# The tail of an encoder layer: the first short tile normalised in the down stage and first through the tail, the other one last

## The chip, the cores and the metric

The kernel runs on one core of a Trainium2 chip. A core has five engines that run their own instruction lists and wait for each other on semaphores: TensorE (PE in the profile, with its weight loads as PEld), VectorE (DVE), ScalarE (ACT), GpSimd (POOL) and SyncE (SP), which starts DMA transfers. The metric is the device time of one execution in microseconds (us). Three runs of the kernel before are shown; a measurement of this kernel tells a change from none at about 0.2%, or 4.6 us.

## The reference, cut to what matters

There are 768 tokens of width 1024: 512 of one request and 256 of another. The layer ends with these steps.

```
def peer(xn, wq, subkeys, u, v):              # xn = rms_norm(x, norm_ffn)
    ...                                       # idx, g: 128 experts of 16384 for each token, and weights
    a = einsum('td,tkd->tk', xb, u[ib])
    act = gelu(a) * gb
    return einsum('tk,tkd->td', act, v[ib])
...
x = x + peer(rms_norm(x, norm_ffn), ...)
gate = sigmoid(rms_norm(x, norm_ple) @ ple_w_gate)
x = x + (p @ ple_w_proj) * gate
return rms_norm(x, norm_final)
```

## The kernel before

The tokens lie in six tiles of 128 rows: tiles 0 to 3 are the long request (A), tiles 4 and 5 the short one (B). `X[:, t]` holds tile t in fp32.

**Down stage.** For tiles 0 to 3 the expert step is done densely: 128 blocks of 128 experts each are multiplied with all four tiles' activations in PE line 1108 and summed over all blocks in the eight PSUM banks, two banks for each tile. A block n needs the high and low bf16 halves of its 128 value rows (ACT line 1468 `cast_v`, DVE line 1988 `split_v`) and of the activations (DVE 1978 `weigh`, ACT 1473 `cast_product`, DVE 1983 `split_product`). After each block PE raises `dn_done`; `cast_v(n + 4)` waits until block n - 4 is through.

**Rows.** For tiles 4 and 5 the chosen value rows are fetched one by one. POOL gathers one row for each of the 128 tokens from HBM (line 730, 512 KB) into one of four buffers, and DVE adds it, times its coefficient, to X (line 1879, a "row" step, 128x1024). There are 128 row steps for tile 4 and 128 for tile 5, in that order; POOL may refill a buffer once its row has been added (`row_used`). Of the 256, 12 run in the stage before, 213 beside the blocks of the down stage (`DOWN_PLAN`, up to block 125; the last of tile 4 at block 68), and the last 31, all of tile 5, in the tail (`TAIL_SHARE`).

**Tail.** DVE waits for `dn_done` of all 128 blocks and adds the sums to X (line 2005, two instructions for each of four tiles; `x_done` counts tiles). Then each tile goes through:

- a norm: ACT squares X and sums (1148), DVE makes the mean and its reciprocal (1519, 1520), ACT takes the root (1139), DVE scales X by it and the gain into `hn2` (1537; two places), PE transposes that in two halves of four 128x128 blocks into PSUM banks 0 and 1 (787), and ACT copies each half into `hT_all` (1184);
- two groups on PE (`contract`, line 793), one for each half of the 1024 columns: eight matmuls with the gate's weight and two with the projection's, all fp32 (the trace shows 20 records for a group). They alternate between PSUM banks 2, 3 and 4, 5. ACT takes the sigmoid (1490), DVE multiplies (2014) and adds to X (2016, raises `pp_used`). Group g may start when `pp_used` has reached g - 1;
- a final norm: the same square, mean and root, and a scaling into `yt` (again line 1537), from where SP writes the tile out (679).

PE takes all four transposes of tiles 0 to 3 (`pleA`), eight groups (four tiles for one column half, then four for the other), the transposes of tiles 4 and 5 (`pleB`), and four groups. DVE does five row steps after each of the first five groups, then four and two; ACT waits for the last row before it squares tile 4. The final norm of tiles 0 to 3 (`finA`) lies after group 7, that of tiles 4 and 5 (`finB`) at the end.

The order on every engine is written out by hand; nothing is scheduled by a program.

Of the kernel before, what the change touches and what calls it, by code (L numbers as in the profile page):

```python
# [21 lines left out]
ALU = mybir.AluOpType  # L22
# [6 lines left out]
P = 128  # L29
D = 1024  # L30
DC = D // P
NT = 6
# [37 lines left out]
NORMS = ("mixB", "mixA", "ffnB", "ffnA", "pleA", "pleB", "finA", "finB")  # L70
NORM_TILES = {"mixB": 2, "mixA": 4, "ffnB": 2, "ffnA": 4, "pleA": 4, "pleB": 2, "finA": 4, "finB": 2}
# [134 lines left out]
TAIL_SHARE = (5, 5, 5, 5, 5, 4, 2, 0)  # L206
TAIL_ROWS = sum(TAIL_SHARE)
LAST_ROWS = LEFT[len(LEFT) - TAIL_ROWS:]
TAIL_PLAN = [take(LAST_ROWS, n) for n in TAIL_SHARE]
# [4 lines left out]
def hymba_layer(nc, x_a, x_b, pT_a, pT_b, norm_mix, w_in, gate_w, gate_b, conv_w, lambda_qk, attn_gain,  # L214
# [3 lines left out]
    with ctx:  # L218
# [120 lines left out]
        hn2 = view(HT_AT, 2, D)  # L339
        junk2 = view(HT_AT + 2 * D, D)  # L340
# [193 lines left out]
        def _(sp):  # L534
# [140 lines left out]
            for t in range(NT):  # L675
                sp.wait_ge(y_ready, t + 1)
                dst = y_a if t < 4 else y_b
                r = (t if t < 4 else t - 4) * P
                sp.dma_start(dst[r:r + P, :], yt[:, t % 4]).then_inc(y_out[t // 4], 16)
# [97 lines left out]
        def _(pe):  # L777
            def norm_transposes(k, tiles, out_of):
                for i, t in enumerate(tiles):
# [321 lines left out]
            for n in range(NK):  # L1101
# [9 lines left out]
                mm.then_inc(dn_done, 1)  # L1111


            pe.wait_ge(x_done, 3)
            for k, tiles in (("pleA", range(4)), ("pleB", range(4, NT))):
                norm_transposes(k, tiles, hn2)
                pe.wait_ge(N["hT"], norms_before(k, "hT") + 2 * len(tiles))
                pe.wait_ge(ple_ready, 48)
                for i in range(2):
                    n = 2 * PER_SEQ + i  # L1120
                    wait_block(n)
                    for t in tiles:
# [9 lines left out]
        def _(act):  # L1132
            a = nc.scalar

            def norm(k, tiles, scratch, loaded=0, ready=None):
                def root(i):
                    act.wait_ge(N["var"], norms_before(k, "var") + i + 1)
                    c = slice(tiles[i], tiles[i] + 1)
                    a.activation(rstd[:, c], var[:, c], ACT.Sqrt).then_inc(N["rstd"], 1)
# [40 lines left out]
            def norm_copies(k, n, into, first=0):  # L1180
                for i in range(2 * n):
# [266 lines left out]
            act.wait_ge(N["hT"], norms_before("pleA", "hT"))  # L1448
# [57 lines left out]
        def _(dve):  # L1506
# [15 lines left out]
            def scaled(k, tiles, i, gain, loads, into):  # L1522
                t = tiles[i]
                dve.wait_ge(N["rstd"], norms_before(k, "rstd") + i + 1)
                if i == 0 and k in ("finA", "finB"):
# [3 lines left out]
                if k == "pleB":  # L1529
                    dve.wait_ge(N["trans"], norms_before("pleA", "trans") + 2 * (i + 3))  # L1530
                elif k == "finB":
                    dve.wait_ge(y_out[0], 16 * 4)
                elif k != "finA" and i >= 2:
# [3 lines left out]
                v.scalar_tensor_tensor(into[:, t % 4 if k in ("finA", "finB") else i % 2], X[:, t], rstd[:, t:t + 1], gain,  # L1537
                                       ALU.mult, ALU.mult).then_inc(y_ready if k in ("finA", "finB") else N["hn"], 1)
# [462 lines left out]
            dve.wait_ge(dn_done, NK)  # L2001
            for t in range(ND):
                for half in range(2):
# [4 lines left out]
            def gated(lo, hi, first, count):  # L2008
                for g in range(lo, hi):
                    i, t = (g - 2 * first) // count, first + (g - 2 * first) % count  # L2010
# [6 lines left out]
                    if first == 0:  # L2017
# [56 lines left out]
```

## Time and profile before

| | |
|---|---|
| three runs | 2319.96, 2321.6, 2322.71 us (median 2321.6) |
| profiled execution | 2323.34 us, its span 2321.6 us |
| PE busy | 2134.7 us (92%) |
| DVE busy | 1862.1 us (80%) |
| ACT busy, POOL busy | 838.8 us (36%), 770.3 us (33%) |
| chain that ended last | DVE 39%, PE 38%, DMA 13% |
| matmuls of the down stage (line 1108) | 665.9 us busy |
| TensorE clock granted, mean | 0.964 of full speed |

The span runs from the first to the last instruction of the profiled execution; its own time has 1.74 us beside it. The shares of busy time are means over stages with different limits, so the tail has to be read by itself, from the views below. All times within the trace count from the start of the span.

### The profile page before, as it was taken

What the parts mean: (1) busy time and instruction counts of PE and PEld (TensorE: products, weight loads), DVE (VectorE), ACT (ScalarE), POOL (GpSimd) and SP (SyncE); (2) the same over time, 40 slices, a digit from 0 to 9 for tenths busy, and PEclk for the clock granted to TensorE, in tenths of its full rate; (3) what the DMA queues carried; (4) which work ended last, traced back from release to release, by engine and by line L of the source; (5) the groups of instructions that cost most, each with busy time, mean ns of one, the idle gap of its engine ahead of it and who ended that gap; (6) DMA issues with size and microseconds to landing.
All of it is one profiled execution on the core that took longest, in us unless ns stands there. A gap on an engine that the chain in (4) does not pass through costs nothing.

```text
span 2321.6 us, 28831 instructions
## 1 busy us (share of the span) xinstructions
PE 2134.7 (92%) x10744; PEld 1074.8 (46%) x10744; DVE 1862.1 (80%) x3479; ACT 838.8 (36%) x1245; POOL 770.3 (33%) x601
## 2 busy tenths in 40 slices
PE   6777998988897999899999999789999999999897
PEld 5345744545453455454454454334444444444443
DVE  6765595688679799999999978688999888888373
ACT  6444213244223344444444444332232333223203
POOL 0000103223232033333433445445445444455150
PEclk9888999998899999999999999989999999999998
DMA  8754525554696478878888899999999999998271
GB/s 304 290 184 136 219 95 186 182 194 143 228 328 205 163 255 317 320 286 321 291 282 313 314 384 356 382 385 366 367 387 389 390 389 387 381 370 327 95 237 62
DMA packets 241260, 650.68 MB, mean 280 GB/s; under 512 B 19040, under 2 KB 93152, under 8 KB 226656
## 3 DMA queue, kind: packets, MB, share of 16 engines
q1 hardware_dynamic: 136976, 302.76, 36.2%
q0 software_dynamic: 74240, 269.52, 31.9%
q10 hardware_dynamic: 29904, 76.56, 8.4%
q8 instruction: 86, 1.41, 0.2%
q14 instruction: 54, 0.44, 0.1%
HBM read 546.00 MB, written 102.76 MB: 279 GB/s over the span
## 4 chain that ended last, share of the span: by engine, by line
DVE 39%; PE 38%; DMA 13%; issue 5%; ACT 3%; POOL 3%; DVEq 0%; ACTq 0%; SPq 0%; POOLq 0%
PE ps L1108 24%; DVE arena L1864 8%; PE ps L811 7%; DMA arena<-peer_u,pk 6%; DMA arena<-peer_v,pk 5%; DVE arena L1754 4%; DVE arena L1956 3%; DVE arena L1951 3%; POOL arena L730 2%; PE ps L793 2%; DVE pk L1786 2%; DVE pk L1783 2%; DVE arena L1596 2%; DVE pk L1785 1%; DVE arena L1784 1%
## 5 line engine op out<-in xcount | busy, mean ns | idle before, releaser
L1064 PE MATMUL ps<-arena 128*128 128x512 bf16 x3072 | 683.9, 383 | 23.5 <-DVE arena L1754 18.1
L1108 PE MATMUL ps<-arena 128*128 128x512 bf16 x3072 | 665.9, 380 | 16.7 <-DVE arena L1983 16.7
L730 POOL DMA_INDIRECT arena<-peer_u,pk x256 | 370.3, 1447 | 746.1 <-DVE pk L1864 563.7
L730 POOL DMA_INDIRECT arena<-peer_v,pk x256 | 368.2, 1438 | 427.3 <-DVE arena L1879 396.6
L1108 PEld LDWEIGHTS ps<-arena 128*128 128x128 bf16 x3072 | 300.9, 98 | 381.7 <-issue 19.9
L1064 PEld LDWEIGHTS ps<-arena 128*128 128x128 bf16 x3072 | 299.7, 98 | 379.4 <-DVE arena L1754 26.2
L811 PE MATMUL ps<-arena 128*128 128x512 bf16 (+1 forms) x2160 | 438.8, 360 | 10.9 <-ACT arena L1197 3.1
L1879 DVE SCALAR_TENSOR_TENSOR arena<-arena,pk 128x1024 f32<-128x1024 f32 x256 | 328.4, 1283 | 78.8 <-DMA arena<-peer_v,pk 69.9
L1864 DVE CUSTOM_DVE_ANT_0 arena<-arena 128x1024 f32<-128x1024 f32 x256 | 306.5, 1218 | 75.7 <-DMA arena<-peer_u,pk 75.0
L811 PEld LDWEIGHTS ps<-arena 128*128 128x128 bf16 x2160 | 214.6, 100 | 211.8 <-issue 32.2
L1468 ACT ACTIVATE arena<-arena 128x1024 bf16<-128x1024 f32 x128 | 134.6, 1054 | 430.0 <-PE ps L1108 237.8
L1430 ACT ACTIVATE arena<-ps 128x512 f32<-128x512 f32 x128 | 76.4, 597 | 328.7 <-PE ps L1064 291.7
L1754 DVE TENSOR_TENSOR arena<-arena 128x1024 bf16<-128x1024 f32 x128 | 156.0, 1220 | 8.2 <-ACT arena L1358 8.1
L1988 DVE TENSOR_TENSOR arena<-arena 128x1024 bf16<-128x1024 f32 x128 | 155.8, 1219 | 0.0
L1358 ACT ACTIVATE arena<-arena 128x1024 bf16<-128x1024 f32 x128 | 135.5, 1060 | 35.7 <-ACT arena L1430 25.1
L1441 ACT ACTIVATE arena<-ps 128x512 f32<-128x512 f32 x128 | 125.9, 1089 | 44.8 <-PE ps L1076 42.0
L793 PE MATMUL ps<-arena 128*128 128x512 f32 (+1 forms) x400 | 127.5, 474 | 1.4 <-ACT arena L1184 1.4
L1983 DVE TENSOR_TENSOR arena<-arena 128x512 bf16<-128x512 f32 x128 | 87.9, 687 | 23.7 <-ACT arena L1473 22.2
L793 PEld LDWEIGHTS ps<-arena 128*128 128x128 f32 x400 | 67.5, 199 | 58.5 <-issue 56.4
L1978 DVE TENSOR_TENSOR arena<-arena 128x512 f32<-128x512 f32 x128 | 87.5, 685 | 0.0
L1076 PE MATMUL ps<-arena 128*128 128x128 bf16 x1024 | 71.6, 222 | 16.5 <-DVE arena L1956 16.5
L1473 ACT ACTIVATE arena<-arena 128x512 bf16<-128x512 f32 x128 | 78.5, 614 | 20.9 <-DVE arena L1978 20.8
(181 smaller groups left out, 1642.9 us busy)
## 6 DMA issues: line engine op xcount, KB each, us to landing
arena<-uT SPq DMA_DIRECT2D x128, 512.0 KB, 5.5
arena<-peer_v SPq DMA_DIRECT2D x64, 1024.0 KB, 15.7
scr_gelu<-arena ACTq DMA_DIRECT2D x128, 256.0 KB, 5.2
scr_gates<-arena ACTq DMA_DIRECT2D x16, 2048.0 KB, 11.8
arena<-scr_gelu SPq DMA_DIRECT2D x64, 512.0 KB, 11.2
arena<-scr_gates SPq DMA_DIRECT2D x32, 1024.0 KB, 16.0
scr_w<-arena SPq DMA_DIRECT2D x13, 2048.0 KB, 11.9
arena<-scr_w SPq DMA_DIRECT2D x13, 2048.0 KB, 10.0
```

The source lines that it names most:

```text
L730: g.indirect_dma_start(out=u_rows[place], out_offset=None, in_=peer_u if r < NS * NSLOT else peer_v, in_offset=bass.IndirectOffsetOnAxis(a ...
L793: mm = nc.tensor.matmul(out, lhs(c), rhs(c), start=(c == 0), stop=(c == n - 1))
L811: mm = nc.tensor.matmul(out, lhs(a, c), rhs(b, c), start=(c == 0 and a + b == 0), stop=(c == DC - 1 and a == 1))
L1064: mm = nc.tensor.matmul(ps[:, n % 2, :], w[n % 4][:, c, :], x[:, c, :], start=(c == 0 and w is uh and x is xh), stop=(c == DC - 1 and w is ...
L1108: mm = nc.tensor.matmul(ps[:, 2 * t + half, :], abf[b][:, pa, k, t * P:(t + 1) * P], vbf[b][:, pv, k, half * 512:half * 512 + 512], start= ...
L1358: a.activation(uh[n % 4], uf[:, n % 4].rearrange("p (c n) -> p c n", c=DC), ACT.Copy).then_inc(uh_done, 1)
L1441: ins = a.activation(gst[p % 2][:, :, at:at + 4].rearrange("p k t -> p t k"), ps[:, 2 + 2 * (u % 2) + b, :].rearrange("p (t k) -> p t k", ...
L1468: a.activation(vbf[b][:, 0, k], vf[b][:, k], ACT.Copy).then_inc(vh_done, 1)
L1754: v.tensor_tensor(ul[n % 4], x, uh[n % 4], ALU.subtract).then_inc(u_split, 1)
L1864: v.tensor_tensor_reduce(x, x, xn[:, i], 1.0, 0.0, ALU.mult, ALU.add, dots[:, i, k:k + 1]).then_inc(row_used, 1)
L1879: v.scalar_tensor_tensor(x, u_rows[place], coef[:, i, k:k + 1], x, ALU.mult, ALU.add).then_inc(row_used, 1)
L1988: v.tensor_tensor(vbf[b][:, 1, k], vf[b][:, k], vbf[b][:, 0, k], ALU.subtract).then_inc(vl_done, 1)
```

## The change

- `NORMS`, `PLE_GROUPS`, `LAST_TILES`: the tail's groups run in the order tile 4 (both halves), tiles 0 to 3 (first half, then second), tile 5 (both halves). The norms are `ple4` (tile 4 alone), `pleA`, `ple5`, `fin` (tiles 4, 0, 1, 2, 3) and `fin5`.
- The norm of tile 4 before the gate lies in the down stage: ACT squares at block 122, DVE makes the mean at block 124, ACT takes the root at block 125, and DVE scales at block 127 into a buffer of its own, `hn4`.
- PE raises `dn_done` in the last block once for each tile, and DVE adds each tile's sums when that tile's count is there.
- Eight rows of tile 5 (`SUM_PLAN`) lie on DVE between the last block and the first sums; 23 stay in the tail (3 after group 1, then 4 after each of groups 2 to 6).
- PE's transposes are spread: tile 4 ahead of group 0, tiles 0 and 1 after group 0, tiles 2 and 3 after group 1, tile 5 after group 8.
- ACT's and DVE's lists follow that order, and the tiles are written out in the order of `LAST_TILES`.

```
+PLE_GROUPS = [(4, 0), (4, 1)] + [(t, i) for i in range(2) for t in range(4)] + [(5, 0), (5, 1)]
+LAST_TILES = (4, 0, 1, 2, 3, 5)
...
-TAIL_SHARE = (5, 5, 5, 5, 5, 4, 2, 0)
-TAIL_ROWS = sum(TAIL_SHARE)
+SUM_ROWS = 8
+TAIL_SHARE = (0, 3, 4, 4, 4, 4, 4, 0)
+TAIL_ROWS = SUM_ROWS + sum(TAIL_SHARE)
...
+        hn4 = view(AV_AT + 2048, 1, D)
...
@@ PE
-                mm.then_inc(dn_done, 1)
+                    if n == NK - 1:
+                        mm.then_inc(dn_done, 1)
+                if n < NK - 1:
+                    mm.then_inc(dn_done, 1)
...
+            def ple_group(g):
+                t, i = PLE_GROUPS[g]
+                k = {0: "ple4", 2: "pleA", 10: "ple5"}.get(g)
+                if k:
+                    pe.wait_ge(N["hT"], norms_before(k, "hT") + 2 * NORM_TILES[k])
...
+            pe.wait_ge(x_done, 1)
+            norm_transposes("ple4", range(1), hn4)
             pe.wait_ge(x_done, 3)
+            pe.wait_ge(ple_ready, 48)
+            ple_group(0)
+            norm_transposes("pleA", range(2), hn2)
+            ple_group(1)
+            norm_transposes("pleA", range(2, 4), hn2)
+            for g in range(2, 9):
+                ple_group(g)
+            norm_transposes("ple5", range(1), hn2)
+            for g in range(9, 12):
+                ple_group(g)
...
@@ ACT, at block n of the down stage
+                if n == NK - 6:
+                    act.wait_ge(row_used, NS * NSLOT + NSLOT)
+                    act.wait_ge(vl_done, NK - GRP)
+                    a.activation(hn4[:, 0], X[:, 4], ACT.Square, accum_out=ssq[:, 4:5]).then_inc(N["ssq"], 1)
+                elif n == NK - 3:
+                    root_of("ple4", (4,), 0)
...
@@ ACT, tail
+            norm_copies("ple4", 1, hT_all, 4)
             norm("pleA", range(4), junk2, ready=(x_done, 1, 1))
-            norm_copies("pleA", 4, hT_all)
-            gates_of(0, 7)
-            act.wait_ge(row_used, 2 * NS * NSLOT)
-            norm("pleB", range(4, NT), junk2)
-            gates_of(7, 8)
-            norm_copies("pleB", 2, hT_all, 4)
-            act.wait_ge(pp_used, 8)
-            norm("finA", range(4), junk2)
-            gates_of(8, 12)
-            norm("finB", range(4, NT), junk2, ready=(pp_used, 11, 1))
+            gates_of(0, 1)
+            norm_copies("pleA", 2, hT_all)
+            gates_of(1, 2)
+            norm_copies("pleA", 4, hT_all, lo=2)
+            gates_of(2, 8)
+            norm("ple5", (5,), junk2, ready=(row_used, 2 * NS * NSLOT, 0))
+            gates_of(8, 9)
+            norm_copies("ple5", 1, hT_all, 5)
+            gates_of(9, 10)
+            norm("fin", LAST_TILES[:5], junk2, ready=(pp_used, 6, 1))
+            gates_of(10, 12)
+            norm("fin5", (5,), junk2, ready=(pp_used, 12, 1))
...
@@ DVE, at block n of the down stage, and after it
-            dve.wait_ge(dn_done, NK)
+                if n == NK - 4:
+                    variance("ple4", (4,), 0)
+                elif n == NK - 1:
+                    scaled("ple4", (4,), 0, wbc2, 4, hn4)
+            background(SUM_PLAN)
             for t in range(ND):
+                dve.wait_ge(dn_done, NK + t)
                 for half in range(2):
                     x = X[:, t, half * 512:half * 512 + 512]
                     ins = v.tensor_tensor(x, ps[:, 2 * t + half, :], x, ALU.add)
                 ins.then_inc(x_done, 1)
...
             norm("pleA", range(4), wbc2, 4, hn2)
-            gated(0, 7, 0, 4)
-            dve.wait_ge(row_used, 2 * NS * NSLOT)
-            norm("pleB", range(4, NT), wbc2, 4, hn2)
-            gated(7, 8, 0, 4)
-            norm("finA", range(4), wbc3, 1, yt)
-            gated(8, 12, 4, 2)
-            norm("finB", range(4, NT), wbc3, 1, yt)
+            gated(0, 2)
+            background(TAIL_PLAN[1])
+            gated(2, 8)
+            norm("ple5", (5,), wbc2, 4, hn2)
+            gated(8, 9)
+            gated(9, 10)
+            norm("fin", LAST_TILES[:5], wbc3, 1, yt)
+            gated(10, 12)
+            norm("fin5", (5,), wbc3, 1, yt)
```

The order of PE's instructions from the last matmul of the down stage (line 1108) on, before: 787 are the transposes (eight for a tile), 793 the matmuls of the groups (ten for a group).

```order
L1108 MATMUL ps<-arena 128x512 x3072
L787 MATMUL ps<-ident,arena 128x128 x32
L793 MATMUL ps<-arena 128x512 x80
L787 MATMUL ps<-ident,arena 128x128 x16
L793 MATMUL ps<-arena 128x512 x40
```

The same stretch of PE now, where the lines are 1113, 792 and 798:

```order
L1113 MATMUL ps<-arena 128x512 x3072
L792 MATMUL ps<-ident,arena 128x128 x8
L798 MATMUL ps<-arena 128x512 x10
L792 MATMUL ps<-ident,arena 128x128 x16
L798 MATMUL ps<-arena 128x512 x10
L792 MATMUL ps<-ident,arena 128x128 x16
L798 MATMUL ps<-arena 128x512 x70
L792 MATMUL ps<-ident,arena 128x128 x8
L798 MATMUL ps<-arena 128x512 x30
```

The 48 transposes and the 120 matmuls are as many as before; one tile's transposes come ahead of the first group, and the others stand between groups.

DVE at the end of the down stage, before: 1978 is `weigh`, 1983 `split_product`, 1879 a row, 2005 the sums, 1519 and 1520 a norm's mean and reciprocal.

```order
L1978 TENSOR_TENSOR arena<-arena 128x512
L1983 TENSOR_TENSOR arena<-arena 128x512
L1879 SCALAR_TENSOR_TENSOR arena<-arena,pk 128x1024 x2
L1983 TENSOR_TENSOR arena<-arena 128x512 x2
L2005 TENSOR_TENSOR arena<-ps,arena 128x512 x8
```

The same place of DVE now (lines 2013, 2018, 1914, 2045, 1551 and 1552; 1572 is the scaling of a norm):

```order
L1551 TENSOR_SCALAR small<-small 128x1
L1552 RECIPROCAL small<-small 128x1
L2013 TENSOR_TENSOR arena<-arena 128x512
L2018 TENSOR_TENSOR arena<-arena 128x512
L1914 SCALAR_TENSOR_TENSOR arena<-arena,pk 128x1024 x2
L2018 TENSOR_TENSOR arena<-arena 128x512 x2
L1572 SCALAR_TENSOR_TENSOR arena<-arena,small 128x1024
L1914 SCALAR_TENSOR_TENSOR arena<-arena,pk 128x1024 x8
L2045 TENSOR_TENSOR arena<-ps,arena 128x512 x8
```

The mean and the scaling of tile 4 stand inside the down stage, and eight rows between its last split and the sums.

ACT at the same place, before: 1473 is `cast_product`, 1148 a square, 1139 a root with the load of its table.

```order
L1468 ACTIVATE arena<-arena 128x1024
L1473 ACTIVATE arena<-arena 128x512 x5
L1148 ACTIVATE arena,small<-arena 128x1024 x2
L1139 ACT_TABLE_LOAD
L1139 ACTIVATE small<-small 128x1
```

ACT there now (1510 is the square of tile 4, 1491 `cast_v`, 1496 `cast_product`, 1158 a root, 1207 a copy of a transposed half, 1171 a square):

```order
L1510 ACTIVATE arena,small<-arena 128x1024
L1491 ACTIVATE arena<-arena 128x1024
L1496 ACTIVATE arena<-arena 128x512 x3
L1158 ACT_TABLE_LOAD
L1158 ACTIVATE small<-small 128x1
L1496 ACTIVATE arena<-arena 128x512 x2
L1207 ACTIVATE arena<-ps 128x4x128 x2
L1171 ACTIVATE arena,small<-arena 128x1024 x2
```

The square and the root of tile 4 stand among the last casts, and the squares of tiles 0 to 3 behind the two copies of tile 4's transposed halves.

## Rows read from the trace of the kernel before

**Rows 1.** Windows: stretch, length, busy PE, PEld, DVE, ACT, POOL; clock, DMA share, GB/s

```profile
2100.00:2110.00 10.00, 10.00 (x48) 4.58 (x47) 9.40 (x12) 3.15 (x4) 6.12 (x5) 1.00 1.04 399
...
2162.00:2167.00 5.00, 5.00 (x25) 2.29 (x24) 0.00 (x0) 0.00 (x0) 0.00 (x0) 1.00 0.94 369
...
2183.30:2197.60 14.30, 5.86 (x32) 4.71 (x32) 10.80 (x20) 10.74 (x22) 0.00 (x0) 0.76 0.00 1
2197.60:2266.60 69.00, 68.93 (x160) 30.32 (x160) 48.39 (x45) 5.46 (x8) 32.79 (x27) 1.00 0.60 206
2266.60:2276.60 10.00, 3.84 (x17) 3.09 (x17) 4.63 (x9) 8.22 (x14) 0.00 (x0) 0.66 0.00 1
2276.60:2311.20 34.60, 34.58 (x80) 15.09 (x80) 10.09 (x18) 9.19 (x17) 0.00 (x0) 1.00 0.15 61
```

**Rows 2.** Timeline of DVE: start, length, instructions, and the idle time before them

```profile
2155.36 1.29 DVE L1983 TENSOR_TENSOR arena<-arena 128x512 bf16<-128x512 f32 x2
2183.29 4.88 DVE L2005 TENSOR_TENSOR arena<-ps,arena 128x512 f32<-128x512 f32 x8 [26.64 <-PE ps L1108]
...
2208.48 5.45 DVE L1879 SCALAR_TENSOR_TENSOR arena<-arena,pk 128x1024 f32<-128x1024 f32 x4
...
2264.11 2.72 DVE L1879 SCALAR_TENSOR_TENSOR arena<-arena,pk 128x1024 f32<-128x1024 f32 x2
...
2315.99 2.48 DVE L1537 SCALAR_TENSOR_TENSOR arena<-arena,small 128x1024 f32<-128x1024 f32 x2 [1.16 <-ACT small L1139]
```

**Rows 3.** Timeline of PE after the down stage

```profile
2197.63 68.93 PE L793 MATMUL ps<-arena 128*128 128x512 f32 x160 [0.71 <-ACT arena L1184]
2272.07 3.82 PE L787 MATMUL ps<-ident,arena 128*128 128x128 f32 x16 [5.51 <-DVE arena L1537]
2276.58 34.60 PE L793 MATMUL ps<-arena 128*128 128x512 f32 x80 [0.69 <-ACT arena L1184]
```

**Rows 4.** Timeline of ACT: two casts in the down stage, first and last of `finA`

```profile
2121.13 1.06 ACT L1468 ACTIVATE arena<-arena 128x1024 bf16<-128x1024 f32 x1 [3.54 <-PE ps L1108]
...
2141.85 1.06 ACT L1468 ACTIVATE arena<-arena 128x1024 bf16<-128x1024 f32 x1 [3.54 <-PE ps L1108]
...
2276.42 1.05 ACT L1148 ACTIVATE arena<-arena 128x1024 f32<-128x1024 f32 x1
...
2283.54 1.28 ACT L1490 ACT_TABLE_LOAD   x1
```

**Rows 5.** The chain that ended last, after the sums: start, length, piece

```profile
2192.55 1.10 PE ps L787 x4
...
2193.68 0.61 ACT arena L1184
...
2194.42 0.64 PE ps L787 x4
...
2195.82 0.64 PE ps L787 x4
```

**Rows 6.** Timeline of POOL: the last four gathers of the down stage, first and last

```profile
2150.54 1.93 POOL L730 DMA_INDIRECT arena<-peer_v,pk  x1 [1.25 <-DVE arena L1879]
...
2156.57 0.94 POOL L730 DMA_INDIRECT arena<-peer_v,pk  x1 [0.30 <-issue]
```

**Rows 7.** DMA issues of 2100 to 2157: median us from issue to landing

```profile
arena<-peer_v,pk POOLq DMA_INDIRECT x21, 8.1
```

**Rows 8.** Line 730 in 2207 to 2267: us from issue to landing

```profile
DMA to landing us min/median/max: 4.3/5.4/6.5
```

**Rows 9.** DMA issues of 2100 to 2322: the last of SP's four loads

```profile
arena<-norm_final SPq DMA_DIRECT2D x1, 512.0 KB, 12.1
```

**Rows 10.** Windows in the first transposes after the sums (columns as in rows 1)

```profile
2190.10:2191.30 1.20, 1.18 (x6) 1.20 (x7) 1.20 (x2) 0.93 (x3) 0.00 (x0) 0.50 0.00 0
...
2193.60:2194.40 0.80, 0.63 (x5) 0.40 (x4) 0.07 (x1) 0.72 (x2) 0.00 (x0) 0.86 0.00 0
2194.40:2195.10 0.70, 0.68 (x6) 0.59 (x7) 0.70 (x1) 0.48 (x2) 0.00 (x0) 1.00 0.00 0
```

More of the change, by code:

```diff
@@ L205 @@
 UP_PLAN, LEFT = plan_up(LEFT)
-TAIL_SHARE = (5, 5, 5, 5, 5, 4, 2, 0)
-TAIL_ROWS = sum(TAIL_SHARE)
+SUM_ROWS = 8
+TAIL_SHARE = (0, 3, 4, 4, 4, 4, 4, 0)
+TAIL_ROWS = SUM_ROWS + sum(TAIL_SHARE)
 LAST_ROWS = LEFT[len(LEFT) - TAIL_ROWS:]
+SUM_PLAN = take(LAST_ROWS, SUM_ROWS)
 TAIL_PLAN = [take(LAST_ROWS, n) for n in TAIL_SHARE]
@@ L674, in _ @@
             sp.dma_start(wbc3, row_of(norm_final)).then_inc(fin_ready, 16)
-            for t in range(NT):
-                sp.wait_ge(y_ready, t + 1)
+            for k, t in enumerate(LAST_TILES):
+                sp.wait_ge(y_ready, k + 1)
                 dst = y_a if t < 4 else y_b
                 r = (t if t < 4 else t - 4) * P
-                sp.dma_start(dst[r:r + P, :], yt[:, t % 4]).then_inc(y_out[t // 4], 16)
+                sp.dma_start(dst[r:r + P, :], yt[:, k % 4]).then_inc(y_out[t // 4], 16)
             sp.wait_ge(y_out[0], 16 * 4)
@@ L778, in norm_transposes @@
             def norm_transposes(k, tiles, out_of):
-                for i, t in enumerate(tiles):
+                for i in tiles:
                     pe.wait_ge(N["hn"], norms_before(k, "hn") + i + 1)
@@ new lines, in _ @@
+                if n < NK - 1:
[5 more added lines that the diff above has]
+                    pe.wait_ge(N["hT"], norms_before(k, "hT") + 2 * NORM_TILES[k])
+                n = 2 * PER_SEQ + i
+                if g < 2:
+                    wait_block(n)
+                else:
+                    pe.wait_ge(pp_used, g - 1)
+                contract(ps[:, 2 + 2 * (g % 2), :], lambda c: hT_all[:, c, t * P:(t + 1) * P], lambda c: W[:, n % 2, c, :])
+                contract(ps[:, 3 + 2 * (g % 2), :], lambda c: pT[:, c, t * P:(t + 1) * P],
+                         lambda c: wp[:, c, 512 * i:512 * i + 512], 2).then_inc(pg_done, 1)
@@ L1178, in cast_w, with norm_copies @@
                     ins.then_inc(w_hi, 1)
-            def norm_copies(k, n, into, first=0):
-                for i in range(2 * n):
+            def norm_copies(k, n, into, first=0, lo=0):
+                for i in range(2 * lo, 2 * n):
                     t, half = first + i // 2, i % 2
@@ L1524, in scaled @@
                 dve.wait_ge(N["rstd"], norms_before(k, "rstd") + i + 1)
-                if i == 0 and k in ("finA", "finB"):
+                if i == 0 and k in ("fin", "fin5"):
                     dve.wait_ge(fin_ready, 16)
@@ L1528, in scaled @@
                     dve.wait_ge(wbc_ready, 16 * loads)
-                if k == "pleB":
-                    dve.wait_ge(N["trans"], norms_before("pleA", "trans") + 2 * (i + 3))
-                elif k == "finB":
+                if k == "ple5":
+                    dve.wait_ge(N["trans"], norms_before("pleA", "trans") + 2 * 3)
+                elif k == "fin" and i == 4:
+                    dve.wait_ge(y_out[1], 16)
+                elif k == "fin5":
                     dve.wait_ge(y_out[0], 16 * 4)
-                elif k != "finA" and i >= 2:
+                elif k != "fin" and i >= 2:
                     dve.wait_ge(N["trans"], norms_before(k, "trans") + 2 * (i - 1))
@@ L1536, in scaled @@
                     dve.wait_ge(N["trans"], norms_before("mixB", "trans") + 2 * (i + 1))
-                v.scalar_tensor_tensor(into[:, t % 4 if k in ("finA", "finB") else i % 2], X[:, t], rstd[:, t:t + 1], gain,
-                                       ALU.mult, ALU.mult).then_inc(y_ready if k in ("finA", "finB") else N["hn"], 1)
+                place = LAST_TILES.index(t) % 4 if k in ("fin", "fin5") else i % 2
+                v.scalar_tensor_tensor(into[:, place], X[:, t], rstd[:, t:t + 1], gain,
+                                       ALU.mult, ALU.mult).then_inc(y_ready if k in ("fin", "fin5") else N["hn"], 1)
             def low_parts(k, i):
@@ L2006, in _, with gated @@
                 ins.then_inc(x_done, 1)
-            def gated(lo, hi, first, count):
+            def gated(lo, hi):
                 for g in range(lo, hi):
-                    i, t = (g - 2 * first) // count, first + (g - 2 * first) % count
+                    t, i = PLE_GROUPS[g]
                     dve.wait_ge(pg_sig, g + 1)
```

30 lines of the change are left out of this document (9 added, 21 removed).

## The prediction

> **What bounds the kernel now.** I read the stretches first [rows 1]. Until 2183.3 PE is busy without a break at the full clock (1.00), whether DVE works beside it (9.40 of 10 us at 2100) or not at all (2162): the end of the down stage is PE's own pace. Then come two stretches in which PE mostly waits: 14.3 us to 2197.6 (5.86 busy) and 10.0 us to 2276.6 (3.84 busy). Around them PE is full again: 68.93 us for eight groups and 34.60 for four, 8.63 a group [rows 3]. So the tail is 14.36 + 68.93 + 10.02 + 34.60 = 127.9 us of PE's sequence, from the last sum (2183.27) to 2311.18, and 10.4 more to the end of the span.
>
> The engines say why PE waits. DVE had ended its work for the blocks at 2156.65 and stood idle for 26.64 us until the sums were there [rows 2]: PE lags by five blocks. A block takes (2141.85 - 2121.13) / 4 = 5.18 us, since `cast_v` follows PE's blocks one for one [rows 4]. After the sums, adding (4.88 us), square, root and scaling lie in a row, with PE idle. The second wait belongs to tile 5: its last rows end at 2266.83 [rows 2], just as group 7 ends, and only then do the squares of tiles 4 and 5 begin; PE waits 5.51 us, then transposes for 3.82 [rows 3].
>
> **The start of the tail.** Square, mean, root and scaling of tile 4 move into the down stage. A row or scaling is 1.3 us of DVE [rows 2], a square 1.05 of ACT [rows 4], and DVE has 26.64 us to spare there; the last row of tile 4 is added at block 68, long before block 122. I cost this at nothing. Two waits are new: ACT's root at block 125 waits for DVE's mean of block 124, with the casts of blocks 126 and 127 queued behind it. DVE's two last splits wait for those, so the last split ends perhaps 0.5 us later, 25 us before PE needs it. The cost would only begin if all this took more than the 26.64.
>
> With the counts raised singly, the sums of a tile are there each 5.18 / 4 = 1.3 us: at 2179.4, 2180.7, 2182.0 and 2183.3. DVE adds each in 4.88 / 4 = 1.22, so `x_done` is 1 at 2180.6 and 3 at 2183.2, when PE ends its last block. PE then transposes tile 4 at once: two halves of 0.64 and a copy of 0.61 behind the second [rows 5], with handovers 2.0 us instead of 14.36. The transposes alone are 1.3, and all in strict alternation 2 x 1.40 = 2.8 (1.40 is the step from one pair of halves to the next: 2194.42 to 2195.82 [rows 5], which I take as the price of one half that must wait for its copy). I take 2.0, as the two halves have a bank each and nothing else stands on ACT.
>
> **The eight rows before the sums.** DVE is free for them at about 2158.5 (2156.65, the delay, and 1.3 of scaling), and they must end by about 2181.5: only `x_done` 3 at 2185.2 holds PE. That is 23 us. The first four rows are in the buffers or on their way: gathered from 2150.54 to 2156.57 [rows 6], landing 8.1 us after issue under the load of that stretch [rows 7], so the last at 2164.7 and row four ends at 2166.0. Each of rows five to eight can be gathered once its buffer is free, 0.3 us after the row four before it. Row eight: issued at 2166.3, landing at 2174.4 by 8.1, or 2171.7 by the 5.4 of the tail [rows 8]; added by 2175.7. SP's four loads run beside; the last took 12.1 us from issue [rows 9] and is not needed before 2185. Slack about 6 us, so nothing.
>
> **The transposes between groups.** Tiles 0 to 3 are squared once ACT has copied tile 4 (2185.2), and scaled by about 2189.5 and 2191, under group 0, which ends at 2185.25 + 8.63 = 2193.9. Then four halves of tiles 0 and 1 stand between groups. The first two have free banks (1.28); the third waits for the copy of the first, which lies behind the sigmoid of group 0 (0.60): 2194.2 + 0.60 + 0.61 = 2195.4, then two more halves to 2196.75: 2.85 us. No copy is waited for, since group 1 is tile 4's. The same after group 1, and there group 2 waits for the last copy, 0.7 more: 3.55. Tile 5 after group 8: two halves, 1.28, and group 9 needs only old data. Together 7.7. Bounds: without any wait for ACT 2.56 + 3.2 + 1.28 = 7.0; ten halves in strict alternation 14.0. I take the waits as worked out.
>
> So PE's sequence: 2.0 + 103.53 + 7.7 = 113.2 us for 127.9: **14.7 us** less, ending at 2296.5.
>
> **What must keep up.** The 23 rows in the tail: 31 rows took 2208.48 to 2266.83, 1.88 us each with four buffers [rows 2]. Now four fall on 8.63 us, 2.16 each, starting with full buffers; the last four follow group 6 (2251.9, DVE at 2254.0) and end by 2261.5. From there DVE's last gated group (1.4), mean and scaling and ACT's square and root take about 4.1, to 2265.6; PE wants tile 5 at 2269.2. Slack 3.6. The final norm of five tiles lies on ACT after sigmoid 9: `finA` took 2276.42 to 2284.82 for four with the reload of the table [rows 4], so with a fifth 1.2 more, 9.6 us from 2280.0 to 2289.6, where sigmoid 10 is due at 2288.0. It is 1.6 late, which hides under group 11 (to 2296.5). Its scaling waits that tile 4's output is out of `yt`, which it has had since about 2285.
>
> **The end.** After the last group the same steps as before, but one scaling instead of the 2.48 us for two [rows 2]: 1.2 us less, 9.2 for 10.4.
>
> **Sum.** 14.7 + 1.2 = 15.9 us. The profiled execution took 2323.34 us and would take 2307.4; the median of the runs shown is 1.74 below it, so I predict **2305.7 us**, 0.7% faster. With the bounds (start 1.3 to 2.8, transposes 7.0 to 14.0, the end give or take 1) the range of this case is 2303.3 to 2313.8; ACT's copies overlap where the banks allow it, so I hold 2303.5 to 2308.5 for likely within it.
>
> **Rivals.**
>
> *Tile 5 comes late.* If gathers land after 8.1 us as in the down stage rather than 5.4, a round of the four buffers takes 4 x 1.88 + 2.7 = 10.2 us instead of 7.5, more than a group: each of the five bursts lags 1.6, 8 us in all, less the slack of 3.6: 4.5 us of PE waiting before group 9, **2310.2**. Against it: SP's loads are over by 2171, and the tail of before showed 4.3 to 6.5 [rows 8]. 6 in 100.
>
> *The clock falls at the transposes.* After its idle time PE transposed at a granted 0.50, the 1.2 GHz level, and four blocks of a half took 1.10 us instead of 0.64 (0.46 more) [rows 5]. If each inserted stretch counted as idle, twelve halves cost 5.5 us: **2311.2**. Against it: in the first transposes of before the clock rose from 0.50 to 0.86 and 1.00 while PE had done nothing but transposes since its idle time [rows 10], and here they follow dense matmuls. The Trainium skill ("TensorE: Matmul & The Clock Gate", Part 4: PE-mode transpose) says the opposite: a transpose does not count as activity and stays at the lower clock. By that rule this rival's 5.5 us would be due; by rows 10, nothing; the trace does not agree with the rule. 6 in 100.
>
> *The first tile isn't hidden.* If `hn4` came after the sums after all, PE would wait as before and 14.36 - 2.0 = 12.4 us of the gain would be gone: **2318.1**, no change that can be measured. It needs DVE to reach its scaling 25 us late. 2 in 100.
>
> *The rows hold back the sums, and it is slower.* DVE runs in order, so rows five to eight stand ahead of every sum. If their gathers did not overlap, each would need 0.3 + 8.1 + 1.3 = 9.7 us, from 2166.0 to 2204.8: PE would wait 23.3 us past 2181.5, which gives **2329**. The point where it decides is 15.9 us of delay: (2197.4 - 2166.0) / 4 = 7.9 us a row. Against it: the last four gathers of the down stage were issued within 6.03 us [rows 6]. 3 in 100.
>
> **Chances.** The forecast holds 83 in 100, the four rivals 6, 6, 2 and 3 as given. A change of 0.2% (4.6 us) is about what a measurement of this kernel can tell from none. The forecast and the first two rivals lie beyond it: faster 0.95, same 0.02, slower 0.03. The range takes in the forecast's own and both small rivals: 2303 to 2312.
>
> **What would show it.** Right: the wait of DVE for the sums is gone or below 5 us; the first group begins 2 us after the last sum; the twelve groups with their transposes take 111 us; no wait of PE for DVE before the transposes of tile 5; the clock stays at 1.00 from the last block to the last group. Wrong: a row ending after 2181.5 (the sums late); tile 5's scaling after 2269; windows at the transposes with a clock near 0.50; a group that waits for `pp_used`, as group 11 would if the final norm of five tiles took 7 us longer than I have it.

## The result and the profile after

| | median of runs | lowest to highest | ratio to before, 95% interval |
|---|---|---|---|
| before, beside it | 2320.78 us (4 runs) | 2318.97 to 2322.71 | |
| after | 2301.12 us (4 runs) | 2299.46 to 2302.56 | 0.9912 [0.9897, 0.9926] |
| after, a second time | 2303.14 us (5 runs; 17 of before: 2320.84) | 2301.05 to 2304.33 | 0.9917 [0.9900, 0.9934] |

Faster, as forecast, but by 17.7 to 19.7 us instead of 15.9. The first median lies 1.9 us below the low end of the range, 2303; the second, of five other runs, lies just inside it.

Windows of the kernel after, from the last sums on (columns as in [rows 1]). The two stretches in which PE waited [rows 1] are gone, and the clock is 1.00 up to the last group:

```profile
2171.60:2176.80 5.20, 5.20 (x26) 2.42 (x25) 3.76 (x6) 0.00 (x0) 0.00 (x0) 1.00 0.34 111
2176.80:2178.70 1.90, 0.96 (x10) 0.75 (x8) 1.39 (x3) 1.35 (x3) 0.00 (x0) 1.00 0.00 0
...
2187.50:2189.70 2.20, 1.81 (x18) 1.59 (x16) 1.21 (x1) 1.84 (x4) 0.00 (x0) 1.00 0.00 0
...
2198.40:2201.50 3.10, 1.97 (x18) 1.51 (x16) 2.37 (x3) 2.66 (x5) 0.00 (x0) 1.00 0.00 0
...
2261.70:2262.60 0.90, 0.90 (x10) 0.90 (x9) 0.09 (x1) 0.72 (x2) 0.00 (x0) 1.00 0.00 0
2262.60:2288.50 25.90, 25.87 (x62) 11.17 (x60) 11.23 (x21) 10.82 (x21) 0.00 (x0) 1.00 0.25 102
2288.50:2297.60 9.10, 0.00 (x0) 0.00 (x0) 2.99 (x5) 3.23 (x5) 0.00 (x0) 0.66 0.14 58
```

The timeline of PE, where [rows 3] had three rows. The starts give the price of each stretch of transposes: 2187.35 to 2189.68 is 2.33 us, 2198.26 to 2201.49 is 3.23, and 2261.68 to 2262.55 is 0.87.

```profile
2134.62 42.25 PE L1113 MATMUL ps<-arena 128*128 128x512 bf16 x195
2176.71 1.04 PE L792 MATMUL ps<-ident,arena 128*128 128x128 f32 x8
2178.69 8.82 PE L798 MATMUL ps<-arena 128*128 128x512 f32 x20 [0.94 <-ACT arena L1207]
2187.35 1.04 PE L792 MATMUL ps<-ident,arena 128*128 128x128 f32 x8
2188.78 1.06 PE L792 MATMUL ps<-ident,arena 128*128 128x128 f32 x8 [0.39 <-ACT arena L1207]
2189.68 8.75 PE L798 MATMUL ps<-arena 128*128 128x512 f32 x20
2198.26 1.04 PE L792 MATMUL ps<-ident,arena 128*128 128x128 f32 x8
...
2201.49 60.35 PE L798 MATMUL ps<-arena 128*128 128x512 f32 x140 [0.74 <-ACT arena L1207]
2261.68 1.04 PE L792 MATMUL ps<-ident,arena 128*128 128x128 f32 x8
2262.55 25.91 PE L798 MATMUL ps<-arena 128*128 128x512 f32 x60
```

DVE after: tile 4 scaled inside the down stage, the last of the eight rows, the sums (which waited 3.40 us, where [rows 2] had 26.64), the last four rows of the tail, and tile 5, scaled by 2257.8, 3.9 us before PE transposes it at 2261.68:

```profile
2150.44 1.28 DVE L1572 SCALAR_TENSOR_TENSOR arena<-arena,small 128x1024 f32<-128x1024 f32 x1
...
2168.35 1.28 DVE L1914 SCALAR_TENSOR_TENSOR arena<-arena,pk 128x1024 f32<-128x1024 f32 x1 [1.11 <-DMA arena<-peer_v,pk]
2173.03 5.17 DVE L2045 TENSOR_TENSOR arena<-ps,arena 128x512 f32<-128x512 f32 x8 [3.40 <-PE ps L1113]
...
2246.68 5.44 DVE L1914 SCALAR_TENSOR_TENSOR arena<-arena,pk 128x1024 f32<-128x1024 f32 x4
...
2256.48 1.28 DVE L1572 SCALAR_TENSOR_TENSOR arena<-arena,small 128x1024 f32<-128x1024 f32 x1 [0.87 <-ACT small L1158]
```

I measure the tail from the end of PE's last record of the down stage (2176.87 here) to the end of the span: 120.7 us, against 138.4 in the profile that the prediction was made from. The expectations below say 120.9 and count from the first transpose, 0.16 earlier.

So this pair of profiles has 17.7 us in the tail, and its spans differ by 24.0. The other 6.3 lie ahead of the last sum, where the change adds work to ScalarE's and VectorE's lists (the norm of tile 4) but leaves PE's order as it was. Two things were open: whether the change moves those stages, and why the tail gave more than 15.9.

### The profile page after: what moved, and what is told of

The parts are those of the page before. It is cut to its first block, busy times and chain, and to the rows that moved or that the text cites. A ratio compares the mean times of both kernels' runs of the same rounds, so it can differ in the third digit from the quotient of the medians.

```text
span 2297.6 us, 28832 instructions
## 1 busy us (share of the span) xinstructions
PE 2126.4 (93%) x10744; PEld 1069.8 (47%) x10744; DVE 1864.4 (81%) x3479; ACT 838.2 (36%) x1245; POOL 768.4 (33%) x601
## 4 chain that ended last, share of the span: by engine, by line
PE 46%; DVE 37%; DMA 9%; issue 4%; ACT 2%; POOL 2%; ACTq 0%; SPq 0%; DVEq 0%; POOLq 0%
PE ps L1113 29%; DVE arena L1899 8%; PE ps L816 7%; DMA arena<-peer_u,pk 6%; PE ps L798 5%; DVE arena L1789 5%; DVE arena L1991 3%; DVE arena L1986 3%; DVE pk L1821 2%; DVE pk L1818 2%; DVE arena L1631 2%; POOL arena L735 2%; PE ps L1069 2%; DVE pk L1820 2%; DVE arena L1819 1%
## 5 line engine op out<-in xcount | busy, mean ns | idle before, releaser
L1069 PE MATMUL ps<-arena 128*128 128x512 bf16 x3072 | 684.2, 383 | 20.2 <-DVE arena L1789 15.2
L1081 PE MATMUL ps<-arena 128*128 128x128 bf16 x1024 | 70.8, 221 | 15.3 <-DVE arena L1991 15.3
L720 POOL TENSOR_SCALAR_AFFINE_SELECT arena<-arena 128x128 f32<-128x128 f32 x48 | 18.2, 399 | 199.1 <-ACT arena L1254 198.7
## 6 DMA issues: line engine op xcount, KB each, us to landing
arena<-peer_v SPq DMA_DIRECT2D x64, 1024.0 KB, 15.9
arena<-scr_w SPq DMA_DIRECT2D x13, 2048.0 KB, 10.5
```

What stands on the lines that cost most here:

```text
L1069: mm = nc.tensor.matmul(ps[:, n % 2, :], w[n % 4][:, c, :], x[:, c, :], start=(c == 0 and w is uh and x is xh), stop=(c == DC - 1 and w is ...
```

## The experiments

All tails in one table, from the end of the last sum to the end of the span:

| kernel | last sum at | tail, us |
|---|---|---|
| before, five profiles | 2183.3, 2177.3, 2179.7, 2178.9, 2179.5 | 138.4, 143.5, 139.2, 139.0, 138.9 (mean 139.8) |
| after, two profiles | 2176.9, 2180.6 | 120.7, 120.7 |
| after, shorter end | 2177.2 | 119.4 |
| after, more transposes | 2179.2 | 123.4 |
| after, sums at once | 2180.2 | 122.7 |
| after, no rows ahead of the sums | 2178.8 | 124.2 |
| after, norm of tile 4 late | 2176.6 | 129.0 |
| before, the rows alone | 2181.4 | 132.7 |
| before, TensorE kept busy | 2171.0 | 137.6 |

**Both kernels again**, with no edit.

> The changed kernel again, nothing edited. Tail theory: the change acts only behind the last sum, where the profile of after has 120.9 us to the end of the span against 138.3 before, 17.4 less; the 6.6 us by which the last sum came earlier in that profile (2176.7 for 2183.3) is variation from run to run of stages that the change does not touch. Then the stretch from the last sum to the end is again 120.9 within 0.5, while the time of the last sum moves by some us, and the ratio settles near 1 - 17.4/2321 = 0.9925. Rival: the change also speeds the stages ahead of the tail. Then the last sum is again near 2177 and the ratio settles near 0.990 (23 us).

> The kernel before against itself, nothing edited. Tail theory: the stretch from the last sum to the end is again 138.3 within 0.5, and the last sum lies anywhere in some us around 2180, so that it can also be near the 2177 of the changed kernel. Rival (the change speeds the earlier stages): the last sum is again near 2183 and never near 2177. The ratio is 1.000 either way, and its interval shows what this measurement can tell.

Measured: after 2303.14 us, ratio 0.9917; before against itself 1.0002 [0.9991, 1.0012]. The last sum lies between 2171.0 and 2183.3 in the seven profiles of kernels built on the one before (median 2179.5), and between 2176.6 and 2180.6 in the seven built on the one after (median 2178.8). The down stage itself, the only stage ahead of the last sum to which the change adds work, shows in the first pair of profiles where the 6.3 us lie. First and last start of its matmuls, before and after:

```profile
L1108 PE MATMUL ps<-arena x3072: 376/379/634, 1516.7 to 2182.9; 128*128 128x512 bf16 x192
...
L1113 PE MATMUL ps<-arena x3072: 379/379/634, 1510.9 to 2176.5; 128*128 128x512 bf16 x192
```

From first to last that is 666.2 and 665.6 us; the 5.8 us between the profiles are there when the stage begins. In all seven profiles of each kind the stage takes 664.1 to 666.2 (before) and 664.7 to 665.6 (after). The rival falls: what comes ahead of the down stage varies from run to run by several us, and no shift by the change shows in it. The tail of after came out the same to 0.1 us. That of before did not: 143.5 for 138.4.

The timeline of PE in that second profile of before, and windows in its second wait:

```profile
2149.75 27.57 PE L1108 MATMUL ps<-arena 128*128 128x512 bf16 x127
...
2269.32 3.84 PE L787 MATMUL ps<-ident,arena 128*128 128x128 f32 x16 [6.61 <-DVE arena L1537]
2273.84 36.52 PE L793 MATMUL ps<-arena 128*128 128x512 f32 x80 [0.69 <-ACT arena L1184]
```

```profile
2271.00:2274.00 3.00, 2.31 (x11) 1.65 (x9) 0.75 (x2) 2.07 (x5) 0.00 (x0) 0.50 0.00 0
2274.00:2277.00 3.00, 3.00 (x4) 1.35 (x5) 0.64 (x4) 2.95 (x5) 0.00 (x0) 0.50 0.00 0
2277.00:2280.00 3.00, 3.00 (x7) 1.29 (x6) 2.41 (x4) 2.83 (x8) 0.00 (x0) 0.88 0.10 41
```

PE waited for tile 5 as in the first profile, but the 0.50 level here reaches 3 us into the matmuls, and the last four groups take 36.52 us instead of 34.60 [rows 3]: 1.9 of the 5.1. The other 3.2: the first transposes took 1.3 longer, which shifted all groups, the rows ended a further 1.9 later, and PE's wait with them.

**A third, fourth and fifth profile of before.**

> The kernel before, nothing edited, for a third profile. The two that are known have 138.3 and 143.5 us from the last sum to the end. Clock theory: the length goes with how long TensorE's clock stays at 0.50 after each of the two waits: where the low stretch reaches into the matmuls of a group, as in the second profile, that group takes 1.9 more and the transposes ahead of it 1.1 to 1.3 more. So I expect a length between 138 and 144, with first groups of 8.9 or 10.8 us. Rival (the rows alone make the difference): the last row's time from the last sum moves by as much as the length does.

> The kernel before, nothing edited, for a fourth profile: as for the third. Length between 138 and 144 us; clock theory and rows theory as there.

> The kernel before, nothing edited, for a fifth profile: as for the third. If the mean of the five lengths is near 140 to 141, the change gains 19 to 20 us in the tail and not the 17.5 of the first pair of profiles.

Measured: 139.2, 139.0 and 138.9, with no slow group; the last row ends 84.7, 84.2 and 84.3 us after the last sum (83.6 in the first profile, 86.8 in the second). So about 139 is usual and 143.5 an outlier, in which both theories have a part. The profile that I worked from had the shortest tail of five. From the first transpose to the first group it took between 7.5 and 8.8 us in the five, and PE's second wait with its transposes between 9.4 and 11.1. The mean, 139.8, was a little below what I expected.

**TensorE kept busy in before's waits.**

```
+            def keep_busy(n):
+                wait_block(2 * PER_SEQ)
+                for i in range(n):
+                    nc.tensor.matmul(ps[:, 0, :], ident[:], W[:, 0, 0, :], start=True, stop=True)
+
+            pe.wait_ge(x_done, 1)
+            keep_busy(6)
             pe.wait_ge(x_done, 3)
             for k, tiles in (("pleA", range(4)), ("pleB", range(4, NT))):
+                if k == "pleB":
+                    keep_busy(6)
                 norm_transposes(k, tiles, hn2)
```

> The kernel before with six fp32 matmuls of 128x512 (0.86 us each, their result is never used) on TensorE in each of its two waits, ahead of the transposes, and nothing else edited. They end at 6.4 and 5.2 us into waits of 6.9 and 5.5 to 6.6 us. Clock theory: the clock stays at 1.00, the transposes lose 1.4 us in each stretch against the first profile, and no group is slow: 135.5 us from the last sum to the end in any execution, against 138.3 to 143.5, and the time is 3 to 6 us below that of before. Rival (the clock has nothing to do with it): 138 to 144 as before, or longer by what the added matmuls delay.

Measured: 137.6 us of tail; the time was 2317.84 us, ratio 0.9989 [0.9978, 1.0001], which the interval doesn't tell from none. PE's timeline (one line of the first stretch, three of the second) and windows at the second wait and the matmuls behind it:

```profile
2180.32 1.06 PE L787 MATMUL ps<-ident,arena 128*128 128x128 f32 x8 [1.36 <-ACT arena L1193]
...
2253.70 5.31 PE L1117 MATMUL ps<-arena,ident 128*128 128x512 f32 x12
2260.33 1.09 PE L787 MATMUL ps<-ident,arena 128*128 128x128 f32 x8 [1.32 <-DVE arena L1546]
2261.77 1.07 PE L787 MATMUL ps<-ident,arena 128*128 128x128 f32 x8 [0.34 <-ACT arena L1193]
```

```profile
2259.00:2263.60 4.60, 2.20 (x18) 1.74 (x17) 3.77 (x4) 4.19 (x8) 0.00 (x0) 1.00 0.00 2
2263.60:2298.20 34.60, 34.57 (x80) 15.09 (x80) 10.09 (x18) 9.19 (x17) 0.00 (x0) 1.00 0.15 61
```

The clock stayed at 1.00 and eight transposes took 1.1 us, but PE waited for the scaled tile all the same, until 6.5 us after the end of group 7, and in the first stretch for ScalarE's copies. By this one profile the clock is worth about 2 us of the tail of before (139.8 - 137.6; 0.8 against the shortest of the five), not the 3 to 8 that I expected. The wait for the rows is the larger part, as the run with the rows alone shows below.

**More transposes.**

```
-                        for c in range(4):
+                        for c in [c for _ in range(4 if k == "ple5" else 1) for c in range(4)]:
```

> The changed kernel with the transposes of tile 5 (two halves, between groups 8 and 9) done four times, the same data to the same place: six more halves on TensorE with no wait in them. My prediction priced a half at 0.64 us: six cost 3.8. The profile of after says that halves in a row cost 0.43 each (0.87 for two between groups), since the 0.64 holds the time until the last one is out: six cost 2.6. The clock rival (a half at the lower clock takes 1.10): six cost 6.6 or, if the clock falls on the way, something between, and the windows show a clock below 1.00.

Measured: 123.4, 2.7 more. The 32 transposes between groups 8 and 9, and their window:

```profile
2264.03 3.66 PE L792 MATMUL ps<-ident,arena 128*128 128x128 f32 x32
2267.53 25.92 PE L798 MATMUL ps<-arena 128*128 128x512 f32 x60
```

```profile
2264.00:2267.50 3.50, 3.50 (x33) 3.46 (x32) 1.39 (x2) 1.19 (x2) 0.00 (x0) 1.00 0.00 0
```

3.50 us from the first to the next group for eight halves, 0.44 each. My 0.64 [rows 5] was the time until the last of four was out, which a following half overlaps. The clock did not move in 3.5 us of nothing but transposes. By the Trainium skill ("TensorE: Matmul & The Clock Gate", Part 4: PE-mode transpose) transposes don't engage the full clock; the trace does not agree: here it stayed at 1.00 to their end, and in the kernel before it rose from 0.50 to 1.00 while PE had only transposes to do [rows 10].

**The norm of tile 4 late.** ScalarE's square and root and VectorE's mean and scaling are taken out of the down stage and put behind `x_done` of all four tiles:

```
@@ ACT, tail
+            act.wait_ge(x_done, ND)
...
+            a.activation(hn4[:, 0], X[:, 4], ACT.Square, accum_out=ssq[:, 4:5]).then_inc(N["ssq"], 1)
+            root_of("ple4", (4,), 0)
             norm_copies("ple4", 1, hT_all, 4)
...
@@ DVE, behind the sums
+            variance("ple4", (4,), 0)
+            scaled("ple4", (4,), 0, wbc2, 4, hn4)
```

> The changed kernel with the norm of tile 4 after the sums: ScalarE squares it when all four tiles have been added. Theory: adding 1.3, square 1.25, table load and root 1.5, scaling 1.3, with handovers 5.7 us during which TensorE waits, then the start as it is: 126.6 us from the last sum to the end, and 127.5 to 129.5 if the clock falls in that wait, so that transposes (0.5 more each) or the first matmuls are slow. Rival (my prediction's third: the whole first stretch of before comes back, 12.4 more): 133.3.

Measured: 129.0, 8.3 more; 2308.51 us. PE's timeline, and its windows:

```profile
2182.08 1.94 PE L792 MATMUL ps<-ident,arena 128*128 128x128 f32 x8 [5.49 <-DVE arena L1571]
2184.91 10.53 PE L798 MATMUL ps<-arena 128*128 128x512 f32 x20 [0.89 <-ACT arena L1207]
```

```profile
2182.00:2185.00 3.00, 2.03 (x9) 1.69 (x9) 0.00 (x0) 1.54 (x3) 0.00 (x0) 0.50 0.00 0
2185.00:2188.00 3.00, 3.00 (x4) 1.39 (x5) 1.32 (x5) 2.91 (x7) 0.00 (x0) 0.50 0.02 5
```

A wait of 5.5 us costs 8.3: the clock is at 0.50 behind it, the transposes take 1.94 instead of 1.04, and group 0 takes 10.53 instead of 8.82. That is also less than the prediction's third rival had for the same edit, 12.4 us: the full first stretch of before, with the norms and transposes of four tiles, does not come back, since only tile 4 stands ahead of group 0.

**Sums at once.**

```
-                dve.wait_ge(dn_done, NK + t)
+                dve.wait_ge(dn_done, NK + ND - 1)
```

> The changed kernel with one part undone: VectorE waits for the sums of all four tiles before it adds the first. My theory: TensorE then waits for the adds, three tiles at 1.22 us = 3.7 us after the last sum before group 0 may start, instead of 2.0: 1.7 us more, 122.6 us from the last sum to the end for 120.9. Rival (the single signals do nothing, since ScalarE squares tiles 0 to 3 only behind tile 4's copies anyway): 120.9.

Measured: 122.7, 2.0 more, where the theory had 1.7; the time, 2301.87 us, can't tell it. PE waits twice for the adds:

```profile
2181.56 1.09 PE L792 MATMUL ps<-ident,arena 128*128 128x128 f32 x8 [1.38 <-DVE arena L2045]
2183.95 8.85 PE L798 MATMUL ps<-arena 128*128 128x512 f32 x20 [1.30 <-DVE arena L2045]
```

**No rows ahead of the sums.**

```
-SUM_ROWS = 8
-TAIL_SHARE = (0, 3, 4, 4, 4, 4, 4, 0)
+SUM_ROWS = 0
+TAIL_SHARE = (0, 5, 5, 5, 5, 5, 4, 2)
```

> The changed kernel with no rows ahead of the sums: all 31 lie in the tail, five after each of groups 1 to 5, then four and two. Theory: the four buffers set the pace, 1.88 us a row from 23.7 us after the last sum: the last row ends 82 us after it, tile 5 is scaled 4.1 later, and TensorE wants it at 85.0: a wait of about 1 us, 122 us from the last sum to the end. Rival: VectorE and the gathers keep up under the groups, the eight rows bought nothing: 120.9. If 1.88 is too low for bursts behind the groups, the wait is longer, up to 5 us.

Measured: 124.2, 3.5 more; 2307.39 us. The rows ran at 1.96 us each and PE waits for tile 5:

```profile
2267.03 1.09 PE L792 MATMUL ps<-ident,arena 128*128 128x128 f32 x8 [3.28 <-DVE arena L1572]
```

The mechanism is right, the pace a little too fast in my sum: 0.08 us on each of 31 rows makes 2.4 us, nearly all by which the loss exceeds the 1 us that I expected.

**The rows alone, in the kernel before.**

```
-TAIL_SHARE = (5, 5, 5, 5, 5, 4, 2, 0)
+SUM_ROWS = 8
+TAIL_SHARE = (5, 5, 5, 4, 4, 0, 0, 0)
...
+            background(SUM_PLAN)
             dve.wait_ge(dn_done, NK)
```

> The kernel before with one part of the change alone: eight rows of tile 5 ahead of the sums and 23 in the tail (five after each of groups 0 to 2, four after 3 and 4), the order of the tiles as before. Theory: the rows end some 68 us after the last sum instead of 83.6; ScalarE squares tiles 4 and 5 behind sigmoid 6, and both are scaled by 82 us, before group 7 ends at 83.3. Of the second wait (10.0 us) only transposes and copies are left, 3.0: 131.3 us from the last sum to the end, or 132.6 with the slower first transposes that another execution of the kernel before showed, for 138.3 and 143.5 in the two executions of it. Rival: something else than the rows holds tile 5 back, and nothing is gained: 138 to 144.

Measured: 132.7 and 2312.02 us, ratio 0.9962 [0.9949, 0.9976]; the first transposes were slow in this profile (2188.28 to 2197.06, 8.8 us), for which I had 132.6. The second wait is gone, group 7 runs into the transposes:

```profile
2197.06 68.93 PE L795 MATMUL ps<-arena 128*128 128x512 f32 x160 [0.69 <-ACT arena L1186]
2265.83 1.04 PE L789 MATMUL ps<-ident,arena 128*128 128x128 f32 x8
2267.26 1.06 PE L789 MATMUL ps<-ident,arena 128*128 128x128 f32 x8 [0.39 <-ACT arena L1186]
2269.07 34.60 PE L795 MATMUL ps<-arena 128*128 128x512 f32 x80 [0.74 <-ACT arena L1186]
```

So the rows alone bring 7.1 of the 19.1 us between the mean of before and after; the rest of the change brings the other 12.0. Undone one at a time in the kernel after, the norm in the down stage (8.3), the rows ahead of the sums (3.5) and the single signals (2.0) make 13.8. The order of the tiles, the spread transposes and the end with one tile were not undone by themselves; how the remaining 5.3 fall on them, or on overlaps between the parts, is open.

**A shorter end.** The last square in halves, the root's table loaded early, and copies ahead of two sigmoids:

```
+            norm_copies("pleA", 2, hT_all)
             gates_of(0, 1)
-            norm_copies("pleA", 2, hT_all)
+            norm_copies("pleA", 4, hT_all, lo=2)
             gates_of(1, 2)
-            norm_copies("pleA", 4, hT_all, lo=2)
...
-            gates_of(10, 12)
-            norm("fin5", (5,), junk2, ready=(pp_used, 12, 1))
+            gates_of(10, 11)
+            act.wait_ge(pp_used, 11)
+            act.wait_ge(N["ssq"], norms_before("fin5", "ssq"))
+            a.activation(junk2[:, 0:512], X[:, 5, 0:512], ACT.Square, accum_out=ssq[:, 5:6]).then_inc(N["ssq"], 1)
+            gates_of(11, 12)
+            a.activation(nl, ident[:, 0:1], ACT.Sqrt)
+            act.wait_ge(pp_used, 12)
+            a.activation(junk2[:, 512:D], X[:, 5, 512:D], ACT.Square, accum_out=ssq[:, 4:5]).then_inc(N["ssq"], 1)
+            act.wait_ge(N["var"], norms_before("fin5", "var") + 1)
+            a.activation(rstd[:, 5:6], var[:, 5:6], ACT.Sqrt, scale=float(D)).then_inc(N["rstd"], 1)
```

VectorE adds the two sums in its mean (one instruction takes both).

> The changed kernel with a shorter end: the first half of tile 5 is squared under the last group, the root's table is loaded while VectorE does the last products, and ScalarE copies the transposed halves of tiles 0 to 3 ahead of the sigmoids of groups 0 and 1. From the profile of after: the table load (1.28 us, from 2291.75) leaves the path but for the 0.35 of mean and reciprocal that it covered, 0.9 less; half a square 0.5 less; each of two waits of TensorE for a copy 0.3 to 0.4 less. Sum 2.1 us: from the last sum to the end 118.8 us for 120.9. Rival: the sigmoids, now behind the copies, are missed elsewhere (group 2 waits for the product of group 0), and the gain is 1.4 or less.

Measured: 119.4, 1.3 less; the median was 2298.72 us, ratio 0.9908 [0.9890, 0.9927], beside 2303.14 for after in the same comparison. The two intervals overlap, so the tail is what shows the gain. ScalarE's table load at 2289.39 now lies under VectorE's last products:

```profile
2289.39 1.28 ACT L1538 ACT_TABLE_LOAD   x1
2290.68 0.20 ACT L1538 ACTIVATE small<-ident 128x1 f32<-128x1 f32 x1
2290.86 0.63 ACT L1540 ACTIVATE arena<-arena 128x512 f32<-128x512 f32 x1
```

By the Trainium skill ("ScalarE: Activation LUTs", What ACT_TABLE_LOAD costs) a drain of 1.38 us comes on top of a load of 1.28; the trace has the 1.28 but not the drain: the load began as the sigmoid ahead of it ended, and the next activation 0.01 us after the load. The copies ahead of the sigmoids brought almost nothing (0.05 us each): the wait for the copy was 0.34 instead of 0.39, so the sigmoid had not been what held it. That is the size of the rival's gain, but not for its reason, since no group waited for a product.

## Why the prediction was right in kind and too small

The sum named four terms for PE's sequence and the end. Each has its measure in the timeline of after:

| term | predicted | measured | from |
|---|---|---|---|
| start, to group 0 | 2.0 | 1.8 | 2176.87 to 2178.69 |
| twelve groups | 103.5 | 103.4 | the four stretches of line 798 |
| transposes between groups | 7.7 | 6.4 | 2.33 + 3.23 + 0.87 |
| the end | 9.2 | 9.1 | 2288.48 to 2297.6 |
| tail | 122.4 | 120.7 | |

**What failed, first:** the term for the transposes between groups, "Together 7.7". It priced a half that follows another at 0.64; in a row it is 0.44. The three stretches took 6.4, less than even the low bound of 7.0, which was built on the same 0.64. That is 1.3 of the 1.7 us by which the tail was mis-sized. One reason in this term was wrong without harm: the copy for which the third half waits was put behind a sigmoid, but with the sigmoid out of the way (the shorter end) PE's wait was 0.34 instead of 0.39 us; so the copy waits for the half that it copies.

**Second:** the base of the sum, "The profiled execution took 2323.34 us and would take 2307.4". Its tail was 138.4; five profiles have a mean of 139.8. I took one execution's waits for the kernel's, though both stretches end in transposes that begin at a low clock, whose length varies (7.5 to 8.8 us in the first), and the second hangs on gathers besides (the last row ends 83.6 to 86.8 us after the last sum). In the new tail the clock stays at 1.00, and no wait of PE ends on the rows. That is 1.4 us on the mean. With both, the gain is 139.8 - 120.7 = 19.1 us, inside both measured intervals (17.2 to 23.9 us, and 15.3 to 23.2).

**Third:** the range. Its low end held 2.4 us for bounds and nothing for the spread of the medians themselves, which for the same kernel came out at 2301.1 and 2303.1. Of the 4.6 us between 2305.7 and 2301.12, 1.7 are the sizes in the table, 1.4 the short tail of that one execution, and 0.8 the median of before (2321.6 in three runs, 2320.78 with the fourth); the last 0.6 to 0.7 is less than these medians can tell. That the first median fell outside the range and the second inside is chance within that spread.

**What held.** The norm of tile 4 hides in the down stage (scaled at 2150.44, 26 us before the last sum); undone, it costs 8.3 (I had 12.4). The eight rows end 7.2 us before the last sum (I had 7.6); undone, 3.5. The single signals are worth 2.0 as a part of the short start, where I had not priced them by themselves.

Tile 5 is scaled 3.9 us before PE wants it (I had 3.6), but that the two agree is luck. I had the last four rows at 1.88 us each and tile 5's norm waiting for them. They found full buffers, took 5.44 us and were done by 2252.12; ScalarE squares tile 5 only at 2253.79, right behind the sigmoid of group 7:

```profile
2253.30 0.60 ACT L1519 ACTIVATE arena<-ps 128x512 f32<-128x512 f32 x1 [7.98 <-PE ps L798]
2253.79 1.05 ACT L1171 ACTIVATE arena<-arena 128x1024 f32<-128x1024 f32 x1
```

So the place of the square in ScalarE's list sets that slack, and the rows have 1.7 us more.

None of the rivals came: gathers in the tail landed after 5.0 to 6.3 us, so tile 5 was not late; the clock did not fall at the transposes; the rows did not hold the sums.

The final norm of five tiles holds sigmoid 10 back by 1.8 us (2281.75, where 8.58 after sigmoid 9 is 2279.92; I had 1.6), and that hides under group 11.

## What to carry to other kernels

A wait of the matrix engine can cost more than its length: here 5.5 us without matmuls cost 8.3, because the clock was at 0.50 behind it. Price instructions that follow each other by the distance of their starts, not by the time until one of them is out. And where a kernel has waits that end on gathers, take its tail from several executions before a change is measured against it: here it spread over 5.1 us in five profiles, while the tail without these waits came out the same to 0.1 us in two.

## What the runs showed that I had not expected

The low clock level can reach into a group: with the norm of tile 4 late, a group of ten fp32 matmuls took 10.5 us with the first 3 us at 0.50, and 8.8 otherwise. After the second wait of before one execution had it and four had not.

The row gathers ahead of the sums slow SP's loads beside them: the last of SP's four loads landed 16.5 us after issue where before it took 12.1 [rows 9]. In the seven profiles with these rows it took 15.0 to 16.5, among them the kernel before with the rows alone (15.2); in the seven without them 10.0 to 12.2, among them the kernel after without them (11.2). Nobody waited for it.

The stretch ahead of the last sum varied by 12 us (2171.0 to 2183.3) over seven profiles in which its code is the same, more than either kernel's tail. Most of that is there when the down stage begins, at 1506.5 to 1516.7. What varies ahead of it was not followed.
